# State updates of gate/up over 128 rows of keys and values instead of 64

## The edit

`vts` and `kwm` get 128 partitions. The upper 64 (called the lower rows of the matmul in the change's own words) are set to zero by VectorE once: those of the values at the start of the program, those of the three `kwm` buffers ahead of the first update. VectorE still writes only partitions 0 to 63 of `kwm` for each update; the two matmuls of the update read all 128 partitions of both. The matmuls of the mLSTM stage go on with the lower 64 partitions.

```diff
-        L.vts = B.alloc([64, 4, 512], BF16)
+        L.vts2 = B.alloc([128, 4, 512], BF16)
+        L.vts = L.vts2[0:64]
...
-        L.kwm = [A.view(a, [64, 256], BF16) for a in (a_c3 + 4096, a_k, a_k + 512)]
+        L.kwm = [A.view(a, [128, 256], BF16) for a in (a_c3 + 4096, a_k, a_k + 512)]
...
             for dc in range(2):
-                ins = pe.matmul(bank(6 + dc), L.kwm[u % 3][:, dc * 128:(dc + 1) * 128], L.vts[:, u // 16, :], start=True, stop=True)
+                ins = pe.matmul(bank(6 + dc), L.kwm[u % 3][:, dc * 128:(dc + 1) * 128], L.vts2[:, u // 16, :], start=True, stop=True)
...
     dve.memset(flat(L.gst), 0.0).then_inc(*up("front_dve", "zeros"))
+    dve.memset(flat(L.vts2[64:128]), 0.0).then_inc(*up("front_dve", "vts zero"))
...
         ins.then_inc(*up("state_dve", "wk"))
+        for k in range(3):
+            ins = dve.memset(L.kwm[k][64:128], 0.0)
+        ins.then_inc(*up("state_dve", "kw zero"))
...
-        dve.tensor_scalar(L.kwm[u % 3], L.kts[:, h, :], L.wkm4[:, h, s_:s_ + 1], None, ALU.mult).then_inc(*up("state_dve", "kw", u))
+        dve.tensor_scalar(L.kwm[u % 3][0:64], L.kts[:, h, :], L.wkm4[:, h, s_:s_ + 1], None, ALU.mult).then_inc(*up("state_dve", "kw", u))
```

## The computation

```python
def _mlstm_chunk_step(carry, xs):
    C, n, m = carry                      # (B,H,K,V), (B,H,K), (B,H)
    q, k, v, ig, lf = xs
    ...
    decay = jnp.exp(bL + m - m_new)                                  # (B,H)
    wk = jnp.exp(bL[..., None] - b + ig - m_new[..., None])          # (B,H,L)
    C_new = decay[..., None, None] * C + jnp.einsum('bhj,bhjd,bhje->bhde', wk, k, v)
    ...

    # SwiGLU channel mixer with sandwich norm
    h2 = _rmsnorm(x, g_pre_ffn)
    f = (jax.nn.silu(h2 @ w_gate.astype(x.dtype)) * (h2 @ w_up.astype(x.dtype))) @ w_down.astype(x.dtype)
```

## Baseline

| | before |
|---|---|
| time, median of 3 runs | 2516.39 us (2516.32 to 2546.42) |
| the profiled execution: its own time | 2516.54 us |
| the profiled execution: span of the slowest core (core 3) | 2514.9 us |
| spans of the 8 cores | 2502.4 to 2514.9 us |
| TensorE matmul busy | 2400.6 us (95%) |
| TensorE weight load busy (overlaps the matmuls) | 1484.6 us (59%) |
| VectorE busy | 894.6 us (36%) |
| ScalarE busy | 514.7 us (20%) |
| chain that ended last, share of TensorE | 86% |
| chain: line 918 (matmuls of gate/up) | 25% |
| chain: line 892 (matmuls of the state updates) | 2% |

### Its profile

One profiled execution on the slowest core, in us unless ns is written; L12 is line 12 of the kernel. 1 busy time (PEld: TensorE's weight loads), 2 busy tenths in 40 slices (PEclk: granted clock), 3 DMA queues, 4 the chain that ended last, 5 costly groups with the idle time before them and its releaser, 6 DMA issues.

```text
span 2514.9 us, 45542 instructions; the slowest of 8 cores (2502.4 to 2514.9 us)
## 1 busy us (share of the span) xinstructions
PE 2400.6 (95%) x18175; PEld 1484.6 (59%) x18175; DVE 894.6 (36%) x1758; ACT 514.7 (20%) x925; POOL 230.7 (9%) x407
## 2 busy tenths in 40 slices
PE   5899999899989999999988999999999999999999
PEld 4655885596454444445655555565565566666555
DVE  2552125314563111111347444444444420001653
ACT  5231014203422110101445100000000111111421
POOL 1010014322520000000000000000000000000000
PEclk9999999999999999999998999999999999999999
DMA  9222622692593346463474667777778754333863
GB/s 240 70 62 47 110 36 35 110 152 37 91 157 66 66 82 100 80 104 61 92 162 142 132 172 185 177 173 183 184 177 179 185 108 85 79 79 102 200 138 89
DMA packets 104209, 297.14 MB, mean 118 GB/s; under 512 B 10114, under 2 KB 43522, under 8 KB 90626
## 3 DMA queue, kind: packets, MB, share of 16 engines
q0 software_dynamic: 40144, 163.66, 39.6%
q1 hardware_dynamic: 57650, 119.39, 14.7%
q10 hardware_dynamic: 6208, 11.18, 1.2%
HBM read 400.98 MB, written 56.85 MB: 182 GB/s over the span
## 4 chain that ended last, share of the span: by engine, by line
PE 86%; DVE 5%; DMA 5%; issue 2%; ACT 2%; POOL 0%; DVEq 0%; SPq 0%; ACTq 0%; POOLq 0%
PE ps L918 25%; PE ps L947 12%; PE ps L652 5%; PE ps L830 5%; PE ps L835 5%; PE ps L842 5%; PE ps L699 4%; PE ps L970 3%; PE ps L880 3%; PE ps L527 2%; PE ps L847 2%; PE ps L500 2%; PE ps L412 2%; PE ps L636 2%; PE ps L892 1%
## 5 line engine op out<-in xcount | busy, mean ns | idle before, releaser
L918 PE MATMUL ps<-big 128*128 128x368 bf16 (+1 forms) x4224 | 664.6, 318 | 7.4 <-ACT big L1276 7.4
L918 PEld LDWEIGHTS ps<-big 128*128 128x128 bf16 x4224 | 409.1, 98 | 266.9 <-issue 39.0
L947 PE MATMUL ps<-big 128*128 128x368 bf16 (+1 forms) x2112 | 324.9, 317 | 0.0
L947 PEld LDWEIGHTS ps<-big 128*128 128x128 bf16 x2112 | 206.7, 98 | 118.2 <-issue 0.4
L1316 ACT ACTIVATE big<-big 128x352 f32<-128x352 f32 (+1 forms) x132 | 66.6, 504 | 576.8 <-DVE big L1921 576.7
L1923 DVE TENSOR_TENSOR big<-ps,big 128x352 f32<-128x352 f32 (+1 forms) x132 | 70.7, 535 | 223.9 <-PE ps L918 223.9
L652 PE MATMUL ps<-big 128*128 128x128 bf16 (+1 forms) x2304 | 134.0, 219 | 0.0
L1801 DVE TENSOR_TENSOR big<-big,ps 128x512 f32<-128x512 f32 (+1 forms) x48 | 25.5, 532 | 303.4 <-PE ps L842 303.4
L970 PE MATMUL ps<-big 128*128 128x368 bf16 (+1 forms) x768 | 129.0, 321 | 2.9 <-ACT big L1331 2.9
L652 PEld LDWEIGHTS ps<-big 128*128 128x128 bf16 (+1 forms) x2304 | 129.9, 99 | 2.1
L880 PE MATMUL ps<-big 128*128 128x368 bf16 (+1 forms) x768 | 120.9, 320 | 10.6 <-ACT big L1305 10.6
(11 more groups left out here) (297 smaller groups left out, 2541.4 us busy)
## 6 DMA issues: line engine op xcount, KB each, us to landing
big<-wgu_t POOLq DMA_DIRECT2D x44, 1024.0 KB, 10.9
big<-sC SPq DMA_DIRECT2D x64, 512.0 KB, 5.9
CS<-big SPq DMA_DIRECT2D x64, 512.0 KB, 6.6
big<-wmg_t POOLq DMA_DIRECT2D x16, 1792.0 KB, 15.4
big<-wdn_t POOLq DMA_DIRECT2D x16, 1408.0 KB, 11.8
big<-x SPq DMA_DIRECT2D x16, 1024.0 KB, 12.5
big<-sC POOLq DMA_DIRECT2D x64, 256.0 KB, 7.0
big<-wpg_t POOLq DMA_DIRECT2D x16, 576.0 KB, 11.3
```

Of the source, the lines that this page charges most:

```text
L918: ins = pe.matmul(bank(bb + half, n), w[:, 16 * half + kc, :], L.h2T[:, kc, t0:t0 + n], start=kc == 0, stop=kc == 15)
L947: ins = pe.matmul(bank(it % 6, n), L.wdt[b % 4][:, kc, :], L.actc[c][:, kc, :], start=kc == 0, stop=kc == 43)
```

## Expected

TensorE was taken to bound the kernel in gate/up; 64 updates x 0.25 us is 16 us off its path, with the zeroing off the path, giving 2500 us, with 2492 to 2510 us for 8 in 10.

## On the chip

Run time went down by 0.64%.

The changed kernel takes 2503.45 us (median of 14 runs) against 2518.33 us (14 runs of the kernel before beside them). The ratio is 0.9936, 95% interval 0.9915 to 0.9958: a gain of 0.64%, 16 us of about 2517 us, between 11 and 21 us by the interval. By the rule of 2% the two count as the same. Runs over 1.5% above the fastest of their kernel (four before, 2619.69 to 2871.43 us, and one after, 2834.53 us with a granted clock of 0.84 to 0.85 on cores 0 to 3 and 0.98 to 0.99 on the others) are left out of the ratio; the medians of the others are 2516.9 and 2503.3 us, 13.7 us apart.

A forecast was written before the change was run, and what follows sets the result against it.

The forecast's parts named there:

- Where it bounds: In gate/up TensorE is busy for the whole stretch at granted clock 1.00, VectorE under half, DMA engines 71%.
- The cause: Around each update, weight loads idle 0.30 and 0.42 us, as if unable to load while matmuls of another row count run.
- The price: Each state update in gate/up loses 0.22 to 0.30 us; 64 updates x 0.25 us take 16 us off TensorE's path.
- The whole: Whole kernel at 2500 us, 2492 to 2510 us for 8 in 10, a gain of 0.7%; within 2% had chance 0.96.
- The way to the other side: Fuller array lowers gate/up's granted clock by a tenth: some 600 us grow by about 60 us, kernel ends at 2560 us.
- the milder miss: Idle time around the updates belongs to the change of line, not of rows, leaving the kernel at 2516 us.

## Review

### Why the prediction was right

The main cause of the gain is that the 64 visits of TensorE from 128-row matmuls of gate/up to the 64-row matmuls of a state update no longer cost 0.21 us each. Gate/up went from 709.2 to 695.5 us on core 3, 13.7 us less, and by 13 us or more on six of the other cores. With the changed kernel's buffers and zeroing kept and only the two matmuls put back to 64 rows, gate/up took 709 us again and the kernel 2517.4 us (one run); with the two 64-row matmuls of each update put apart, so that there were 128 visits instead of 64, the kernel took 13 us more than before (ratio 1.0053, interval 1.0036 to 1.0071). With the matmuls put apart in the changed kernel, over 128 rows, gate/up was only some 2 us longer than in the changed kernel itself, because of 13 waits for VectorE. With the updates of the changed kernel reading 96 rows the whole gain stayed (gate/up 695.8 or 695.9 us on seven cores and 694.1 us on one; one run), so what costs is not just any difference of row count. What makes 64 rows cost and 96 not, no run shows.

Point by point:

- Where it bounds. The prediction said that TensorE sets the time of gate/up, and that its own lost time goes straight off the end. Right: 13.2 us were won between the first and the last update on core 3, and from the start of down to the end it took 476.4 us instead of 477.1 us, so nothing was given back there.
- The cause. It read idle time of 0.30 and 0.42 us ahead of the weight loads on either side of an update, with no semaphore behind it, as loads that could not go on while matmuls of the other row count ran. Right for 64 rows and 128: before, these loads began 0.24 to 0.25 us and 0.30 us behind the start of the matmul ahead, about 0.09 us behind its last column, and after the change 0.001 to 0.002 us behind its start; for 96 rows and 128 it does not hold, where they begin as early as that. On core 3 no load of an update stands idle after the change (64 times and 19.2 us of it before), and of a visit's cost nothing is left. That no semaphore was to blame was read from the profile's mark alone, which also stands on loads that do wait for VectorE, as it did on 13 loads when the two matmuls of an update were put apart over 128 rows. Here the reading was true: before the change VectorE had ended 2.78 us or more ahead of the loads of every update on core 3.
- The price. It forecast 0.25 us an update, the middle of 0.22 to 0.30 us, and 16 us in all. Measured are 0.21 us and 13.2 to 13.7 us. The step that was off is the upper end: 0.30 us (and 0.37 us in the stretch with two steps) still held the 0.08 us that every step of gate/up loses with or without an update (32 matmuls at 2.5 ns). After the change the same stretches lose 0.09 and 0.16 us. With that taken off both times, the traces of before gave 0.21 to 0.22 us.
- The whole. 2500 us were forecast with 2492 to 2510 us, 2503.45 us measured. The ratio says 16 us, but its interval (11 to 21 us) holds the 13.7 us of gate/up, and the medians of 2516.9 and 2503.3 us are 13.7 us apart too, so that nothing shows a second gain. That the ratio's 16 us are the very 16 us of the forecast is chance: the forecast was some 2 us too high. The slowest core is another one in each profile: core 3 before began gate/up at 1328.6 us, core 7 after at 1324.8 us, and core 7 lost 3 us in gate/up that the others did not. Once its TensorE waited 3.14 us for VectorE, which had waited 10.54 us for a state from memory. The difference of the slowest spans, 15.0 us, is 3.8 us of an earlier start, 10.4 us of gate/up and 0.8 us behind it. Why the start of gate/up differs by 8 to 12 us between cores, before and after alike, stays open.
- The way to the other side. A lower granted clock from a fuller array did not come: it is 1.00 in the stretch before and after. Nor did the milder miss, idle time that belongs to the change from one line to another: updates over 128 rows stand on a line of their own too, and their idle time is gone.

Here is the wait of core 7, in its timeline (PE and VectorE):

```profile
1940.03 1.28 DVE L1894 SCALAR_TENSOR_TENSOR big<-big,ps 128x1024 f32<-128x1024 f32 x1 [10.54 <-DMA big<-sC]
...
1941.45 0.59 PE L893 MATMUL ps<-big 128*128 128x512 bf16 x2 [3.14 <-DVE big L1894]
```

### What to carry to other kernels

Where a few matmuls with 64 rows stand among matmuls with 128, look at the weight loads on either side of them: idle time without a named releaser, here 0.30 and 0.42 us, stood where the change of row count cost its 0.21 us, although the busy share of TensorE stood at 100% (180.00 of 180.00 us). It is a hint and no proof, since the same mark stood on loads that waited for VectorE; see when the engine that they could wait for had ended. Filling the spare rows with zeros once took it away here for the price of a few VectorE writes (1.76 and 0.82 us), as long as the buffers have the partitions free; otherwise keep the short matmuls together, since a visit cost 0.21 us here with one matmul as with two. To size such a gain, measure two stretches of different length and take off what the same stretch loses without the suspect.

### What the runs showed of the hardware

- A change from 128-row to 64-row matmuls and back cost 0.21 us at a granted clock of 1.00, whether one or two 64-row matmuls stood in between (gate/up 709 us with 64 visits, 722.6 us with 128, 695.5 us with none). 96 rows among 128 cost nothing (5.20 us for 32 matmuls and an update, with 128 rows 5.21 us, with 64 rows 5.41 us).
- Idle time of the weight loads overstates the loss: 0.30 + 0.42 us of it went with 0.21 us of lost time.
- Matmuls of 352, 368 and 512 columns over 128 rows followed each other at 149.2, 155.8 and 215.8 ns at a granted clock of 1.00 (core 3 after, means): 0.417 ns a column and 2.5 ns a matmul.
- 128-row weight loads did go on under 128-row matmuls: 96 matmuls and their loads passed in 14.74 us, where the columns alone are 14.51 us at 0.417 ns a column and 96 loads of 98 ns are 9.4 us, and the loads around an update began 0.001 to 0.002 us behind the start of the matmul ahead. So did 96-row loads under 128-row matmuls and the other way round, with the same 0.001 to 0.002 us.
- A 64-row load behind 128-row matmuls did not: it began 0.24 to 0.25 us behind the start of the last of them. Nor did a 128-row load behind a 64-row matmul, 0.30 us behind its start with two matmuls to an update and 0.31 us with one. By 0.417 ns a column that is 0.09 to 0.10 us behind the last column.
